# A hybrid SSD and RWKV-7 layer on eight cores: narrow C tiles in the convolution, and another order of work in the WKV input stage

**Trace summary.** One profiled execution on the slowest core, in us unless ns is written; L12 is line 12 of the kernel. 1 busy time (PEld: TensorE's weight loads), 2 busy tenths in 40 slices (PEclk: granted clock), 3 DMA queues, 4 the chain that ended last, 5 costly groups with the idle time before them and its releaser, 6 DMA issues. The chain is left out here.

```text
span 1206.5 us, 16706 instructions; the slowest of 8 cores (1172.2 to 1206.5 us)
## 1 busy us (share of the span) xinstructions
PE 918.6 (76%) x6873; PEld 570.6 (47%) x6873; DVE 588.9 (49%) x1020; ACT 274.1 (23%) x500; POOL 232.4 (19%) x186
## 2 busy tenths in 40 slices
PE   5688989794886899999989982410557875879996
PEld 2366767651543444544444541310556775334442
DVE  1659999334688300046565653259578653110001
ACT  0153233122420100045444443000111111010001
POOL 1163434004443000012222223000003720000000
PEclk9889999886978899898878875555677897889999
DMA  9522222357652979215333325944374434954771
GB/s 280 173 78 81 70 86 72 90 200 205 182 171 79 329 253 302 72 57 172 135 135 136 136 78 167 230 121 107 82 183 98 102 89 141 330 236 174 254 313 70
DMA packets 112171, 189.08 MB, mean 157 GB/s; under 512 B 36832, under 2 KB 87328, under 8 KB 104544
## 3 DMA queue, kind: packets, MB, share of 16 engines
q1 hardware_dynamic: 112096, 188.03, 49.3%
HBM read 162.02 MB, written 25.99 MB: 156 GB/s over the span
## 5 line engine op out<-in xcount | busy, mean ns | idle before, releaser
L141 PE MATMUL rw_pa<-h,rw_w 128*128 128x512 f32 (+1 forms) x384 | 151.7, 561 | 0.8 <-PEq L2193 0.8
L249 PE MATMUL ada_ps<-ada_w,ada_wide 128*128 128x512 f32 x192 | 89.4, 622 | 25.7 <-DMA ada_w<-in_w_ada 25.7
L141 PEld LDWEIGHTS rw_pa<-h,rw_w 128*128 128x128 f32 x384 | 73.7, 223 | 71.4 <-issue 71.4
L513 DVE SCALAR_TENSOR_TENSOR cv_acc<-cv_pad,vec,cv_acc 128x512 f32<-128x512 f32 (+1 forms) x96 | 104.9, 1093 | 3.4
L133 PE MATMUL cv_ps<-h_hi,cv_w_hi 128*128 128x512 f32 x192 | 79.0, 412 | 13.5 <-POOL h_lo L384 12.2
L117 POOL TENSOR_TENSOR cv_w_lo<-cv_w_raw,cv_w_hi 128x1024 fp32r<-128x1024 f32 x24 | 65.6, 2732 | 111.2 <-ACT cv_w_hi L113 111.2
L148 PE MATMUL ff_pu<-up_w,h 128*128 128x512 f32 x176 | 79.3, 605 | 8.5 <-DMA up_w<-in_w_gu 5.3
L133 PE MATMUL cv_ps<-h_hi,cv_w_lo 128*128 128x512 f32 x192 | 76.8, 400 | 0.0
L133 PE MATMUL cv_ps<-h_lo,cv_w_hi 128*128 128x512 f32 x192 | 76.7, 399 | 0.0
L249 PEld LDWEIGHTS ada_ps<-ada_w,ada_wide 128*128 128x128 f32 x192 | 37.9, 200 | 72.9 <-issue 69.1
L1311 POOL TENSOR_TENSOR rw_dec<-rw_cum,rw_dec 128x640 f32<-128x640 f32 x8 | 12.3, 1540 | 265.4 <-DVE rw_cum L1373 265.4
(11 more groups left out here) (324 smaller groups left out, 1698.1 us busy)
## 6 DMA issues: line engine op xcount, KB each, us to landing
ada_w<-in_w_ada SPq DMA_DIRECT2D x12, 2048.0 KB, 12.3
up_w<-in_w_gu SPq DMA_DIRECT2D x11, 2048.0 KB, 12.0
mo_w<-in_w_m SPq DMA_DIRECT2D x8, 2048.0 KB, 16.8
rw_w<-in_w_rkv SPq DMA_DIRECT2D x8, 1664.0 KB, 8.9
cv_w_raw<-in_w_xbc SPq DMA_DIRECT2D x24, 512.0 KB, 3.8
dn_w<-in_w_down SPq DMA_DIRECT2D x11, 1024.0 KB, 6.8
wk_ab<-scratch_chan SPq DMA_DIRECT2D x34, 256.0 KB, 4.6
dt_z_w<-in_w_z SPq DMA_DIRECT2D x4, 2048.0 KB, 14.2
```

The costliest lines, as they stand in the source:

```text
L141: last = pe.matmul(out, w[:, k, :], x[:, k, cols], start=(k == 0), stop=(k == KD - 1))
L249: last = pe.matmul(self.ps[:, n % self.banks, :], self.wide[:, k, :], wt[:, k, :], start=(k == 0), stop=(k == KD - 1))
L513: dve.scalar_tensor_tensor(out=dst, in0=src, scalar=wi, in1=dst, op0=ALU.mult, op1=ALU.add)\
```

**Timings so far.**

| what | value |
|---|---|
| time before | 1232.79 us, median of 2 runs (1217.63 to 1247.94) |
| profiled execution | 1208.58 us, its span 1206.5 us |
| busy over the span | PE 76%, DVE 49%, ACT 23%, POOL 19% |
| convolution, TensorE's first and last product | 62.2 and 226.0 us |
| evictions of the last two C tiles start at | 220.79 and 226.39 us |
| WKV input stage, r, k, v projections | 509.4 to 719.1 us |
| granted TensorE clock, 130 to 250 us and 560 to 720 us | 0.93 and 0.80 |
| PE busy in 560 to 720 us | 147.8 of 160 us |

**Reference program.**

```python
h    = rmsnorm(x, norm1_w) * (1 + sc1) + sh1
z, xbc, dt_raw, rw, gates = split(h @ w_in)
# Mamba branch
xbc  = silu(centred_dwconv(xbc, conv_w, conv_b))      # 5 taps along the tokens
xm, bm, cm = split(xbc, [M_INNER, M_INNER + M_GROUPS * M_STATE])
# RWKV branch
xx   = rw + mu_shift * (shifted - rw)                 # r, k, v and low-rank parts
decay = exp(-exp(-softplus(-w_logit) - 0.5))
a    = sigmoid(a0 + ...)
kk   = k * k_k;  kk = kk * rsqrt(sum(kk * kk) + 1e-12)     # per head
k_dir = k * (1 + (a - 1) * k_a)
```

**Patch.** In the convolution the subtraction for the low part moves from GpSimd to VectorE from the third tile on, right behind the first tap. The first tap is now the centre one, which needs no pads, and the pads are filled by GpSimd. The four C tiles are projected in plain float32, without rounded parts, for the 128 own tokens and two on each side. In the WKV input stage the scans of a pair are put ahead of v's mix on VectorE, and ScalarE takes the exponentials ahead of the copies of the turned tiles.

```diff
@@ -104,17 +104,20 @@
         self.lo = ctx.enter_context(nc.sbuf_tensor(tag + "_w_lo", [P, 2, width], F32R))
 
     def load(self, sp, t):
-        if t >= 2:
-            sp.wait_ge(self.low, t - 1)
         sp.dma_start(self.raw[:, t % 2, :], self.source(t)).then_inc(self.w_in[t % 2], 16)
 
+    def arrived(self, eng, t):
+        eng.wait_ge(self.w_in[t % 2], 16 * (t // 2) + 16)
+
     def round_tile(self, act, t):
-        act.wait_ge(self.w_in[t % 2], 16 * (t // 2) + 16)
+        self.arrived(act, t)
         act.activation(self.hi[:, t % 2, :], self.raw[:, t % 2, :], ACT.Copy).then_inc(self.high, 1)
 
-    def low_part(self, pool, t):
-        pool.wait_ge(self.high, t + 1)
-        pool.tensor_tensor(self.lo[:, t % 2, :], self.raw[:, t % 2, :], self.hi[:, t % 2, :].bitcast(F32),
+    def low_part(self, eng, t):
+        eng.wait_ge(self.high, t + 1)
+        if t > 0:
+            eng.wait_ge(self.low, t)
+        eng.tensor_tensor(self.lo[:, t % 2, :], self.raw[:, t % 2, :], self.hi[:, t % 2, :].bitcast(F32),
                            ALU.subtract).then_inc(self.low, 1)
 
     def parts(self, t):
@@ -399,6 +402,7 @@
     with ExitStack() as ctx:
         sb = lambda n, shape: ctx.enter_context(nc.sbuf_tensor("cv_" + n, shape, F32))
         pad, acc, res = sb("pad", [P, 2, SLOTS, OWN + 2 * PAD]), sb("acc", [P, 2, SLOTS, OWN]), sb("res", [P, 3, T])
+        wrapped = sb("wrapped", [P, M_GROUPS, 2 * PAD])
         weights = SplitStream(nc, sem, ctx, "cv", n_tiles, KD * P, lambda t: io["w_xbc"][t])
         norm = FirstNorm(nc, sem, ctx, g, h)
         ps = ctx.enter_context(nc.psum_tensor("cv_ps", [P, 2, T], F32))
@@ -409,17 +413,46 @@
 
         slots = lambda n: SLOTS if n < TURNED else 1
 
+        AHEAD = 2
+        center = lambda n: pad[:, n % 2, 0:slots(n), PAD:PAD + OWN]
+
         @block.sync
         def _(sp):
             for t in range(n_tiles):
+                if t >= TURNED + 2:
+                    sp.wait_ge(full, t - 1)
+                elif t >= 2:
+                    sp.wait_ge(weights.low, t - 1)
                 weights.load(sp, t)
 
         @block.gpsimd
         def _(pool):
             weights.low_part(pool, 0)
             norm.part(pool)
-            for t in range(1, n_tiles):
+            for t in range(1, AHEAD):
                 weights.low_part(pool, t)
+
+            def edges(n):
+
+                dst, src = pad[:, n % 2], pad[:, n % 2, :, PAD:PAD + OWN]
+                border = lambda a, b: g.p("border")[:, a:b].unsqueeze(2).to_broadcast([P, b - a, PAD])
+                left, right = slice(0, PAD), slice(OWN + PAD, OWN + 2 * PAD)
+                pool.wait_ge(padded, n + 1)
+                if n >= 2:
+                    pool.wait_ge(tap, M_CONV * (n - 1))
+                if n >= TURNED:
+                    wide = wrapped[:, n - TURNED:n - TURNED + 1, :]
+                    pool.tensor_tensor(dst[:, 0:1, left], wide[:, 0:1, 0:PAD], border(0, 1), ALU.mult)
+                    pool.tensor_tensor(dst[:, 0:1, right], wide[:, 0:1, PAD:2 * PAD], border(1, 2), ALU.mult).then_inc(edged, 1)
+                    return
+                pool.tensor_tensor(dst[:, 0:1, left], src[:, SLOTS - 1:SLOTS, OWN - PAD:OWN], border(0, 1), ALU.mult)
+                pool.tensor_tensor(dst[:, 1:SLOTS, left], src[:, 0:SLOTS - 1, OWN - PAD:OWN], border(1, SLOTS), ALU.mult)
+                pool.tensor_tensor(dst[:, 0:SLOTS - 1, right], src[:, 1:SLOTS, 0:PAD], border(1, SLOTS), ALU.mult)
+                pool.tensor_tensor(dst[:, SLOTS - 1:SLOTS, right], src[:, 0:1, 0:PAD], border(0, 1), ALU.mult)\
+                    .then_inc(edged, 1)
+
+            for n in range(n_tiles):
+                edges(n)
 
         @block.tensor
         def _(pe):
@@ -432,11 +465,19 @@
                 last.then_inc(turned, 1)
 
             for n in range(n_tiles):
-                pe.wait_ge(weights.low, n + 1)
+                if n < TURNED:
+                    pe.wait_ge(weights.low, n + 1)
+                else:
+                    weights.arrived(pe, n)
                 if n >= 2:
                     pe.wait_ge(padded, n - 1)
-                ready = (lambda k: pe.wait_ge(norm.parted, k + 1)) if n == 0 else None
-                project_split(pe, ps[:, n % 2, :], weights.parts(n), h, ready).then_inc(full, 1)
+                if n < TURNED:
+                    ready = (lambda k: pe.wait_ge(norm.parted, k + 1)) if n == 0 else None
+                    project_split(pe, ps[:, n % 2, :], weights.parts(n), h, ready).then_inc(full, 1)
+                else:
+                    w = tiles_of(weights.raw[:, n % 2, :])
+                    project(pe, ps[:, n % 2, 0:OWN + PAD], w, g.h, slice(0, OWN + PAD))
+                    project(pe, ps[:, n % 2, T - PAD:T], w, g.h, slice(T - PAD, T)).then_inc(full, 1)
                 if 2 <= n < TURNED + 2:
                     turn(n - 2)
 
@@ -463,8 +504,12 @@
                 act.wait_ge(full, n + 1)
                 if n >= 2:
                     act.wait_ge(tap, M_CONV * (n - 1))
-                act.activation(pad[:, n % 2, :, PAD:PAD + OWN], by_slot(ps[:, n % 2, :]), ACT.Copy).then_inc(padded, 1)
-                if n + 2 < n_tiles:
+                if n >= TURNED:
+                    sides = wrapped[:, n - TURNED, :]
+                    act.activation(sides[:, 0:PAD], ps[:, n % 2, T - PAD:T], ACT.Copy)
+                    act.activation(sides[:, PAD:2 * PAD], ps[:, n % 2, OWN:OWN + PAD], ACT.Copy)
+                act.activation(center(n), by_slot(ps[:, n % 2, 0:OWN * slots(n)]), ACT.Copy).then_inc(padded, 1)
+                if n + 2 < TURNED:
                     weights.round_tile(act, n + 2)
                 if n > 0:
                     silu(n - 1)
@@ -473,22 +518,6 @@
         @block.vector
         def _(dve):
             norm.scale(dve)
-
-            def edges(n):
-
-                dst, many = pad[:, n % 2], slots(n)
-                src = dst[:, :, PAD:PAD + OWN]
-                border = lambda a, b: g.p("border")[:, a:b].unsqueeze(2).to_broadcast([P, b - a, PAD])
-                left, right = slice(0, PAD), slice(OWN + PAD, OWN + 2 * PAD)
-                dve.wait_ge(padded, n + 1)
-                dve.tensor_tensor(dst[:, 0:1, left], src[:, SLOTS - 1:SLOTS, OWN - PAD:OWN], border(0, 1), ALU.mult)
-                if many == 1:
-                    dve.tensor_tensor(dst[:, 0:1, right], src[:, 1:2, 0:PAD], border(1, 2), ALU.mult).then_inc(edged, 1)
-                    return
-                dve.tensor_tensor(dst[:, 1:SLOTS, left], src[:, 0:SLOTS - 1, OWN - PAD:OWN], border(1, SLOTS), ALU.mult)
-                dve.tensor_tensor(dst[:, 0:SLOTS - 1, right], src[:, 1:SLOTS, 0:PAD], border(1, SLOTS), ALU.mult)
-                dve.tensor_tensor(dst[:, SLOTS - 1:SLOTS, right], src[:, 0:1, 0:PAD], border(0, 1), ALU.mult)\
-                   .then_inc(edged, 1)
 
             def finish(n):
                 if n in B_TILES:
@@ -498,18 +527,21 @@
                     dve.wait_ge(turned, n + 1)
                     dve.tensor_copy(tok[:, :, P * n:P * n + P], by_slot(pt[:, n % 2, :])).then_inc(copied, 1)
 
+            TAPS = [PAD] + [i for i in range(M_CONV) if i != PAD]
             for n in range(n_tiles):
-                edges(n)
-                dve.wait_ge(edged, n + 1)
+                dve.wait_ge(padded, n + 1)
                 if n >= 2:
                     dve.wait_ge(acted, n - 1)
                 dst = acc[:, n % 2, 0:slots(n), :]
-                for i in range(M_CONV):
+                for m, i in enumerate(TAPS):
                     src, wi = pad[:, n % 2, 0:slots(n), i:i + OWN], cw[:, n, i:i + 1]
-                    if i == 0:
+                    if m == 0:
                         dve.tensor_scalar(dst, src, wi, None, ALU.mult).then_inc(tap, 1)
+                        if AHEAD <= n + 2 < TURNED:
+                            weights.low_part(dve, n + 2)
+                        dve.wait_ge(edged, n + 1)
                     else:
-                        dve.wait_ge(tap, M_CONV * n + i)
+                        dve.wait_ge(tap, M_CONV * n + m)
                         dve.scalar_tensor_tensor(out=dst, in0=src, scalar=wi, in1=dst, op0=ALU.mult, op1=ALU.add)\
                            .then_inc(tap, 1)
                 if n >= 3:
@@ -1284,14 +1316,14 @@
                 if n >= 1:
                     act.wait_ge(kk_done, 2 * n)
                 act.activation(inv[:, :], k_[:, s, :], ACT.Square, scale=g.v("k_k")[:, n:n + 1]).then_inc(sq_done, 1)
-                if n >= 1:
-                    take_turned(n - 1)
                 act.wait_ge(before, n + 1)
                 if n >= 2:
                     act.wait_ge(carried, n - 1)
                 act.activation(gg[:, s, :], cum[:, s, :], ACT.Exp, scale=-LOG_DECAY).then_inc(g_done, 1)
                 act.activation(dec[:, s, :], dec[:, s, :], ACT.Exp, scale=-LOG_DECAY).then_inc(gbef_done, 1)
```

(18 more changed lines are left out.)

**Effect.** Run time went down by 4.0%.

| | before | after |
|---|---|---|
| median of the first comparison | 1226.12 us (10 runs) | 1158.09 us (12 runs) |
| ratio of undisturbed runs, 95% interval | | 0.9601 [0.9561, 0.9641] |
| the same kernels measured again, later and together | 1191.77 us (23 runs) | 1159.28 us (6 runs), ratio 0.9753 [0.9709, 0.9796] |
| span of the profiled execution's slowest core | 1206.5 us | 1153.5 us |
| convolution, eviction of the first tile to that of the twentieth | 128.7 to 129.1 us on six cores, 131 on two | 120.5 us (122.1 on one core) |

Their median span in the later measurement was 1178.4 us before (137 spans) and 1147.8 us after (40): 30.6 us, or 2.6%.

A forecast was written before the change was run, and what follows sets the result against it. In the convolution neither TensorE nor VectorE was seen as running without a break; in the WKV input stage TensorE waited for VectorE. Gains of 13 + 5 + 17 = 35 us, off a level between 1208.6 and 1232.8, gave 1190 us, range 1167 to 1213.

The forecast's parts named there:

- The stage's term: WKV input stage: scans move into VectorE's idle time, TensorE's wait nearly vanishes; about 2.5 us times seven, 17 us.
- The full tiles' term: Convolution's full tiles: low-part subtraction moves to VectorE, loop settles near 6.2 us; 0.7 us times 19 tiles, about 13 us.
- The C tiles' term: Convolution's four C tiles: 32 narrow instructions each, about 4.3 us instead of 5.6, or 5 us together.
- The sum: Convolution and WKV input stage together: 13 + 5 + 17 = 35 us, giving about 1190 us.
- The stated way to fail: Both stages: lower TensorE clock, GpSimd's edge copies hold up VectorE's taps; gains shrink to a third, about 1222 us.

**Why the prediction held, and where its terms were off.**

**The main cause is that TensorE no longer waits for VectorE in the WKV input stage.** The norm of kk and the turned v share a ring of four accumulator banks. The scans stood on VectorE between v's mix and the read of the norm, so TensorE waited 21.8 us in seven pairs on an undisturbed core (17.3 us on a lowered one, where it gets there later; the prediction's row had 14.8 us of these, in six pairs). With the scans in VectorE's idle time the wait is 1.0 us. The proof is the reverse: with three spare scans put at that place, and nothing of the change undone, TensorE waited 24.5 us, the undisturbed cores' median span was 1171.5 us, and the ratio to the kernel before was 1.0012 [0.9918, 1.0105]. Measured beside it, a kernel that had the change but for narrow C tiles, and no pause, had 1146.7 us, and the kernel before 1175.9 us.

**The stage's term was sized a little low.** The prediction gave 17 us, from 2.5 us per pair on the slowest core. Changed alone, the stage took 20.5 us off the undisturbed cores (1174.2 to 1153.7 us, 4 and 6 spans); in the whole change the first projection to the next stage's first product fell from 222 to 202 us. The row had been read on a core at a lowered clock, where the pause is shorter because TensorE's own work is slower. On a core at 1.00 the same wait was 3 us per pair. The stage gained by the scans' new place only: with the exponentials put back behind the turned copies the stage was about 2 us shorter still, since TensorE otherwise waits 4.8 us for a bank that ScalarE has not copied yet.

**The full tiles' term was too large.** For each of them the prediction said 0.7 us, 13 us in all. VectorE's part was right: its tile is 0.52 + 0.43 + 1.23 + 3.11 + 0.68 = 6.0 us, and the tap that had taken 2.8 us beside GpSimd's subtraction in most tiles (3.0 us at the longest) takes 0.75 us. The Trainium skill, SBUF — State Buffer, section "Who interferes with whom", says that a VectorE instruction with two SBUF inputs contends with a GpSimd one that reads SBUF, and that the later of them is blocked until the first ends; the trace agrees: in the tile of 182 us GpSimd's subtraction ran from 181.90 to 184.86 us, and the tap that started at 182.64 us ended only at 185.42 us; with the subtraction off GpSimd no tap is above 753 ns. But the spacing fell from 6.78 us (128.8 us over 19 tiles, not the 6.9 us read from two of them) to 6.34 us (120.5 over 19), not to 6.2: 8.3 us. Ahead of every second turn TensorE still waits 0.58 us for VectorE's copy.

**The C tiles' term was about right in the stage and wrong in the time.** The prediction said 5 us; the four tiles went from 25.5 to 19.0 us on six cores. On the other two they took 23.5 us. Each of the eight cores waits 1.7 us ahead of a turn between these tiles and falls to a clock of 0.50 (1.2 GHz) within 2.5 us of the start of that wait. Six come back within the next tile, whose 32 narrow instructions last 4.6 to 5.3 us; cores 5 and 6, the two of 23.5 us, stay down for 13.7 us and need 6.88 us in place of 3.63. With wide tiles no core fell there, but the wait was gone too, so the runs don't separate the wait from the narrowness. And with wide tiles put back the undisturbed cores had 1146.7 us, as with narrow ones (1146.6 and 1147.8 us). What the convolution gains here is given back later. From the first product of the WKV stage, the one behind the WKV input stage, to the end it took 441.3 to 448.9 us on the eight cores with wide tiles and 447.4 to 455.5 us with narrow ones, and on core 0 4.0 us of the 4.8 lie in the WKV stage itself (261.1 against 265.1 us to the next stage's first product). What makes it longer was not tried.

**The sum came close for an undisturbed core, in part by luck, and left out a term for the comparison.** It said 35 us; 30.6 us were measured on undisturbed cores (1178.4 to 1147.8 us). The two halves were off in opposite ways: 18 us were forecast for the convolution, which changed alone was worth about 10, and 17 us for the stage, worth about 20. The time that the sum led to, 1190 us, was taken off a level of 1225 us, between the profiled time and the median before, which lowered cores had lengthened; the kernel after took 1158.09 us, under the lower end of the range of 1167 to 1213 us. As a share the forecast was 3.5% of the 1232.79 us, and 4.0% and 2.5% were measured. The first comparison's 4.0% are some 48 us. What it has beyond the 30.6 us fits a difference in clock: in the profiled execution of before, four cores stood at 0.81 for most of the stage, its projections there took 208 to 210 us in place of 187, and one of these cores set the time; after, none was at 0.81, and all took 171 to 172 us. The prediction had that 0.80 in its rows and took it as given for both kernels. In the later measurement, where 9 of the 23 runs of the kernel before had no lowered pair, the ratio was 0.9753 [0.9709, 0.9796].

**The stated way to fail happened in one small place.** It said that TensorE with fewer pauses would get a lower clock in both stages and that GpSimd's edge copies would hold up the taps, for a time of 1222 us. (A third of 35 us off the same level of 1225 us would be 1213 us.) In the WKV input stage the clock rose instead, from 0.83 (0.97 on undisturbed cores) to 0.98 or 0.99. In the convolution it fell, among the four C tiles only, which had been at 1.00 before. And the four edge copies, 0.19 to 0.37 us each, end while VectorE waits for or runs the low part; the taps waited for them 1.0 us in all on the slowest core.

**What stays open** is what brings the lasting drop to 0.81, and whether the pauses make it likelier in this stage. With empty pauses such a drop began in this stage on 8 of 24 profiled cores, without them on none of 64. But with the pause put back it began on none of eight, and the pauses are not needed for it: of the 25 drops in eleven profiles 20 begin in other stages, 15 of them in kernels without empty pauses. Each takes both cores of a pair and lasts about 160 us (24 of the 25: 158 to 162). So the drop of the kernel before covered the rest of the stage (565 to 725 us) because it began there, not because the pauses went on. And filling the pauses of the kernel before left lowered pairs in 9 of 13 runs against 14 of 23, with a ratio of 1.0068 [1.0029, 1.0107].

**What to carry to other kernels.**

When several stages of a pipeline share a ring of accumulator banks, look for the engine whose read frees the bank that TensorE wants next, and put nothing ahead of that read that could be done in its idle time: moving 3.6 us of scans, once for each of eight pairs of heads, was worth 20 us here. Read a wait on a core at full clock as well as on the slowest one, and ask of a gain measured against the slowest of eight cores how much of it is the clock. A stage that ends earlier need not bring the end forward: of the 5.5 us of the C tiles next to nothing arrived there.

**What the runs showed of the hardware.**

- Behind two of the pauses of each undisturbed core of the kernel before, one of 2.8 and one of 4.6 us, the clock fell to 0.50 for a few microseconds (0.59 over 4 us on core 0). That costs little: with the pauses filled the projections took 185 us in place of 187.
- Among the narrow products a wait of only 1.7 us was followed by a clock of 1.2 GHz on all eight cores, for part of the next tile on six of them (4.6 to 5.3 us for its 32 instructions) and for 13.7 us on the other two (6.88 us for them, against 3.63 us at full clock). In a later profile of the same kernel one core of eight kept its clock behind the same wait.
- A subtraction of 128x1024 float32 into rounded parts took 1.23 us on VectorE, and 2.96 us on GpSimd beside VectorE's taps.
